# Expert loop of a two-layer decoder: fewer halved weight loads, eight fixed experts, a split first gather and a later sort

## The edit

Six things are changed. Only the loads for group 3 (positions 6 and 7), for group 25 and for the loop behind it are still halved; all others are one 2 MB load that waits for the complete gate/up of the group before. Eight experts are fixed instead of six, so that positions 6 and 7 don't need the order table; the early four-expert groups are 4 and 6 instead of 3 and 5. The first gather makes the slots of groups 0 and 1 together, three quarters of it from the high parts first and then from the low ones, the fourth quarter as in later gathers. The sort's matmuls follow group 0's gate/up, and its tables and the weighted one-hots of group 0 follow on VectorE. The gather of group 1 in the middle of group 0 is gone. In the loop at the end, the one-hots of the next iteration are made in its first group, behind the weighted one-hots, and no longer at the end of its second.

```diff
@@ -56,11 +56,13 @@
 OVER = 32
 NCOL = NJ * NE + 1
 NOBLK = NJ * NE
-FIXED = 6
+FIXED = 8
+RESIDENT = 6
 SLOTS = 7
 SHARED_AT = (10, 14)
-SIZES = [0 if g in SHARED_AT else 4 if g in (3, 5, 8, 13, 19, 25) else 2 for g in range(26)]
+SIZES = [0 if g in SHARED_AT else 4 if g in (4, 6, 8, 13, 19, 25) else 2 for g in range(26)]
 GROUPS = len(SIZES)
+HALVED = (3, 25)
 STARTS = [sum(SIZES[:g]) for g in range(GROUPS + 1)]
 TAIL = STARTS[GROUPS]
 IN_GROUP = [g for g in range(GROUPS) for _ in range(SIZES[g])]
...
@@ -321,7 +334,10 @@
             def load(name, src):
                 sp.dma_start(unit(name), src).then_inc(unit_sem[loaded_at[name][0]], 16)
 
-            def gate_up(L, p, src, part):
+            def gate_up(L, p, src):
+                sp.dma_start(E(SLOT_OF[p])[:, 0:GU], src[:, 0:GU]).then_inc(S(f"gu{p // 2 % 4}_loaded_{L}"), 16)
+
+            def gate_up_half(L, p, src, part):
                 ks = slice(part * (GU // 2), part * (GU // 2) + GU // 2)
                 sp.dma_start(E(SLOT_OF[p])[:, ks], src[:, ks]).then_inc(S(f"{GATE_UP[part]}{p // 2 % 4}_loaded_{L}"), 16)
 
...
@@ -361,21 +376,31 @@
 
             def expert_loop(L):
 
-                sp.wait_ge(S("sorted_mm"), L + 1)
-                down(L, 4, experts_d[L, 4])
-                sp.wait_ge(S("ordered"), L + 1)
-                for q in range(FIXED, TAIL, 2):
+                for q in range(RESIDENT, TAIL, 2):
                     ps = range(q, q + 2)
-                    es = [sp.value_load(order[0:1, L, p:p + 1], min_val=0, max_val=NE - 1) for p in ps]
-                    for p, e in zip(ps, es):
-                        sp.wait_ge(S(f"gu_front_{L}"), FREED_BY[p] + 1)
-                        gate_up(L, p, chosen(L, e), 0)
-                    for p, e in zip(ps, es):
-                        sp.wait_ge(S(f"gu_mm_{L}"), FREED_BY[p] + 1)
-                        gate_up(L, p, chosen(L, e), 1)
-                    for p, e in zip(ps, es):
+                    if q == FIXED:
+                        sp.wait_ge(S("ordered"), L + 1)
+                    if q < FIXED:
+                        weights = [experts_d[L, p] for p in ps]
+                    else:
+                        weights = [chosen(L, sp.value_load(order[0:1, L, p:p + 1], min_val=0, max_val=NE - 1)) for p in ps]
+                    if IN_GROUP[q] in HALVED:
+                        for p, w in zip(ps, weights):
+                            sp.wait_ge(S(f"gu_front_{L}"), FREED_BY[p] + 1)
+                            gate_up_half(L, p, w, 0)
+                        for p, w in zip(ps, weights):
+                            sp.wait_ge(S(f"gu_mm_{L}"), FREED_BY[p] + 1)
+                            gate_up_half(L, p, w, 1)
+                    else:
+                        for p, w in zip(ps, weights):
+                            sp.wait_ge(S(f"gu_mm_{L}"), FREED_BY[p] + 1)
+                            gate_up(L, p, w)
+                    if q == RESIDENT:
+                        sp.wait_ge(S("sorted_mm"), L + 1)
+                        down(L, 4, experts_d[L, 4])
+                    for p, w in zip(ps, weights):
                         sp.wait_ge(S(f"down_mm_{L}"), 2 * FREED_BY[p] + 2)
-                        down(L, p, chosen(L, e))
+                        down(L, p, w)
                 sp.wait_ge(S("table"), L + 1)
                 n = sp.value_load(tab[0:1, L, 0, TABLE - 1:TABLE], min_val=NITER_MIN, max_val=NITER_MAX)
                 with sp.Fori(0, n) as i:
...
@@ -581,14 +604,28 @@
                                        oh[:, c, :], j == 0 and c == 0, j == 1 and c == TC - 1)
                     m.then_inc(S(f"gather_mm_{L}"), 1)
 
-                def exact_gather(b, j, bank_no):
-
-                    for kk in range(4):
-                        k = 4 * j + kk
+                def first_gather():
+
+                    banks = (6, 5, 7)
+
+                    def part(q, x, c, first):
+                        for kk in range(2):
+                            k = 2 * q + kk
+                            m = mm(PS[:, banks[q], kk * 2 * P:(kk + 1) * 2 * P], x[:, c, k * P:k * P + P], oh[:, c, :],
+                                   first and kk == 0, x is x_lo and c == TC - 1 and kk == 1, True)
+                        return m
+
+                    for q in range(3):
                         for c in range(TC):
-                            m = mm(PS[:, bank_no, kk * P:kk * P + P], x_res[:, c, k * P:k * P + P],
-                                   oh[:, c, own(b)].bitcast(F32), c == 0, c == TC - 1)
-                    m.then_inc(S(f"gather_mm_{L}"), 1)
+                            part(q, x_hi, c, c == 0)
+                    pe.wait_ge(S("x_lo"), 2 * L + 1)
+                    for q in range(3):
+                        part(q, x_lo, 0, False)
+                    pe.wait_ge(S("x_lo"), 2 * L + TC)
+                    for q in range(3):
+                        part(q, x_lo, 1, False).then_inc(S(f"gather_mm_{L}"), 1)
+                    pe.wait_ge(S(f"gathered_{L}"), 2)
+                    gather(3, 5)
 
                 def scatter(c):
 
@@ -614,7 +651,8 @@
                 router(1)
                 residual(0, 1)
                 residual(1, 0)
-                residual(1, 1)
+                for _ in range(2):
+                    mm(bank(7), cst[:, C_AI:C_AI + P], x_res[:, 1, half(1)], True, True)
 
                 pe.wait_ge(S("picked"), TC * (L + 1))
                 for c in range(TC):
@@ -627,9 +665,9 @@
                     m = mm(PS[:, 4, 2 * P:3 * P], selb[:, cc, :, :].rearrange("p a e -> p (a e)"), ones_b,
                            cc == 0, cc == TC - 1)
                 m.then_inc(S("rank_mm"), 1)
-                pe.wait_ge(S("first_onehot"), L + 1)
-                exact_gather(0, 0, 6)
-                exact_gather(0, 1, 5)
+                residual(1, 1)
+                pe.wait_ge(S(f"onehot_{L}"), 1)
+                first_gather()
 
                 def overflow():
                     pe.wait_ge(S("over"), 1 * L + 1)
...
@@ -660,17 +698,11 @@
                             nc.tensor.transpose(PS[:, 4, 0:P], mrep.rearrange("p c e -> p (c e)"), ident)
                             nc.tensor.transpose(PS[:, 4, P:2 * P], w8.rearrange("p c e -> p (c e)"), ident
                                                 ).then_inc(S("rank_t_mm"), 1)
-                        if first and k == KC // 2:
-                            sort()
                         if k == KC // 2:
-                            for j, n in loads:
+                            for j, n in rests:
                                 pe.wait_ge(S(f"gu_rest{j}_loaded_{L}"), n)
-                        if first:
-                            pe.wait_ge(S(f"gathered_{L}"), k // (KC // 2) + 1)
-                        elif b == 0 and k % 2 == 0:
+                        if b == 0 and k % 2 == 0:
                             pe.wait_ge(S(f"gathered_{L}"), it * 4 + max(k // 2 + 1, 3 if own_gather else 1))
-                        elif second and k == 0:
-                            pe.wait_ge(S(f"gathered_{L}"), 4)
                         for s, slot in enumerate(slots):
                             r = b * P + s * rows
                             m = mm(PS[s * rows:s * rows + rows, 6, :], xg[:, k, r:r + rows],
@@ -679,14 +711,10 @@
                             m.then_inc(S(f"gu_front_{L}"), 1)
                     m.then_inc(S(f"gu_mm_{L}"), 1)
                     if first:
-                        pe.wait_ge(S(f"onehot_{L}"), 1)
-                        exact_gather(1, 0, 4)
-                        exact_gather(1, 1, 5)
+                        sort()
                     else:
                         pe.wait_ge(S(f"y_out_{L}"), g * 2)
                     if next_gather:
-                        if second:
-                            pe.wait_ge(S("x_lo"), 2 * L + TC)
                         pe.wait_ge(S(f"onehot_{L}"), it + 2)
                         gather(0, 4)
                         gather(1, 5)
@@ -704,18 +732,19 @@
                     m.then_inc(S(f"turn_h_{L}"), 1)
                     if not first:
                         scatter(1)
-                    pe.wait_ge(S(f"weighted_{L}"), g + 1)
-                    for c in range(TC):
-                        m = nc.tensor.transpose(PS[:, 7, (2 + c) * P:(3 + c) * P], ohw[:, c, :], ident)
-                    m.then_inc(S(f"turn_mm_{L}"), 1)
-
+                    def turn_weights():
+                        pe.wait_ge(S(f"weighted_{L}"), g + 1)
+                        for c in range(TC):
+                            m = nc.tensor.transpose(PS[:, 7, (2 + c) * P:(3 + c) * P], ohw[:, c, :], ident)
+                        m.then_inc(S(f"turn_mm_{L}"), 1)
+
+                    if not first:
+                        turn_weights()
                     for j, n in loads:
                         pe.wait_ge(S(f"down{j}_loaded_{L}"), n)
                     if shared:
                         arrived(pe, f"sh2_{L}")
```

(105 more changed lines are left out.)

## The computation

```python
scores = sigmoid(xt @ router_w); choice = scores + router_b
# keep the 4 best of 8 groups, then the 8 best experts of each token
w = scores[chosen] / sum * ROUTED_SCALE
for e in experts:                      # D_MODEL 1024, D_EXPERT 256
    xs = xt[tokens of e]
    hdn = silu(xs @ w_gate[e]) * (xs @ w_up[e])
    acc[tokens of e] += (hdn @ w_down[e]) * w
out = acc + (silu(xt @ s_gate) * (xt @ s_up)) @ s_down
x = layer_norm(DN_ALPHA * x + out, ln_g, ln_b)
x = x + (p @ ple_w) * sigmoid(x @ ple_gate_w)
```

## Baseline

| | us |
|---|---|
| median of 3 runs | 1283.33 (1281.8 to 1286.61) |
| the profiled execution, its own time | 1281.91 |
| its span in the trace | 1280.1 |
| PE busy | 1190.5 (93%) |
| VectorE (DVE) busy | 407.8 (32%) |
| ScalarE (ACT) busy | 259.2 (20%) |
| moved by DMA | 461.68 MB, mean 361 GB/s |
| DMA share and rate from 290 to 510 us | 1.01, 421 GB/s |

### One profiled run, no edit

The page is one execution under the profiler, slowest core; times in us unless marked ns, Lnnn a source line. Parts: engine busy times, 40 slices in busy tenths (PEclk is TensorE's granted clock), DMA queues, the critical chain, the costliest instruction groups (busy, mean ns, idle before and its releaser), DMA issues.

```text
span 1280.1 us, 15826 instructions
## 1 busy us (share of the span) xinstructions
PE 1190.5 (93%) x5998; PEld 614.1 (48%) x5998; DVE 407.8 (32%) x1100; ACT 259.2 (20%) x465; POOL 0.7 (0%) x9
## 2 busy tenths in 40 slices
PE   7998999969999999599999998999699999997898
PEld 6866544424455444244545555444344444443344
DVE  4656232222222222224311244322122223222151
ACT  1512221101122122012312421111111121111121
POOL 0000000000000000000000000000000000000000
PEclk9999999979999999799999998999899999999899
DMA  9955899999999999999722366999999999999980
GB/s 367 419 209 225 342 403 419 421 420 421 421 420 421 421 420 421 422 421 421 293 107 99 114 279 282 405 418 420 421 421 421 421 421 421 420 420 421 421 334 33
DMA packets 65021, 461.68 MB, mean 361 GB/s; under 512 B 7345, under 2 KB 7858, under 8 KB 9394
## 3 DMA queue, kind: packets, MB, share of 16 engines
q1 hardware_dynamic: 63792, 456.89, 86.4%
q10 hardware_dynamic: 1154, 3.79, 0.8%
HBM read 459.60 MB, written 1.05 MB: 360 GB/s over the span
## 4 chain that ended last, share of the span: by engine, by line
PE 68%; DMA 17%; SPq 10%; DVE 3%; issue 1%; DVEq 0%; ACT 0%
PE ps L457 65%; DMA weights<-in_experts 17%; SPq L326 6%; SPq L329 3%; PE ps L544 1%; SPq L369 1%; PE ps L703 1%; DMA weights<-in_win 1%; PE ps L709 1%; DVEq L1454 0%; DVE x_res L1240 0%; DVE stats L1494 0%; PE ps L841 0%; DVE sorting L1285 0%; DVE x_lo L1311 0%
## 5 line engine op out<-in xcount | busy, mean ns | idle before, releaser
L457 PE MATMUL ps<-weights,xT 128*64 128x512 f32 (+3 forms) x2080 | 518.0, 602 | 60.9 <-DMA weights<-in_experts 38.2
L457 PEld LDWEIGHTS ps<-weights,xT 128*64 128x64 f32 (+2 forms) x2080 | 181.2, 138 | 314.6 <-issue 299.7
L457 PE MATMUL ps<-weights,scratch 128*64 128x512 f32 (+2 forms) x1024 | 261.6, 597 | 0.7 <-DVE scratch L1399 0.7
L457 PE MATMUL ps<-scratch,xT 128*64 128x512 f32 (+2 forms) x384 | 153.0, 552 | 1.4 <-ACT xT L902 1.4
L1406 DVE SCALAR_TENSOR_TENSOR y_lo<-ps,slot_weight,y_hi 128x512 fp32r<-128x512 f32 x112 | 84.1, 751 | 157.3 <-ACT y_hi L902 157.3
L457 PEld LDWEIGHTS ps<-weights,scratch 128*64 128x64 f32 (+2 forms) x1024 | 82.3, 135 | 104.0 <-issue 103.4
L902 ACT ACTIVATE y_hi<-ps,slot_weight 128x512 fp32r<-128x512 f32 x112 | 77.0, 687 | 245.0 <-PE ps L457 245.0
L1396 DVE TENSOR_TENSOR scratch<-scratch,ps 128x256 f32<-128x256 f32 x56 | 23.6, 422 | 316.6 <-ACT scratch L902 316.6
L902 ACT ACTIVATE scratch<-ps 128x256 f32<-128x256 f32 (+2 forms) x68 | 26.8, 394 | 437.9 <-PE ps L457 434.6
L902 ACT ACTIVATE xT<-ps 128x512 f32<-128x512 f32 x132 | 78.5, 598 | 115.5 <-PE ps L457 96.3
L457 PE MATMUL ps<-onehot,x_hi 128*128 128x256 f32 x416 | 86.1, 289 | 0.0
(11 more groups left out here) (178 smaller groups left out, 724.2 us busy)
## 6 DMA issues: line engine op xcount, KB each, us to landing
weights<-in_experts SPq DMA_DIRECT2D x324, 1024.0 KB, 24.2
scratch<-in_experts SPq DMA_DIRECT2D x60, 1024.0 KB, 23.2
weights<-in_pgate SPq DMA_DIRECT2D x8, 1024.0 KB, 26.9
weights<-in_wkv SPq DMA_DIRECT2D x8, 1024.0 KB, 27.2
weights<-in_win SPq DMA_DIRECT2D x7, 1024.0 KB, 20.2
weights<-in_shared SPq DMA_DIRECT2D x6, 1024.0 KB, 10.3
weights<-in_wout SPq DMA_DIRECT2D x4, 1024.0 KB, 27.7
weights<-in_wq SPq DMA_DIRECT2D x4, 1024.0 KB, 26.5
```

The costliest lines, as they stand in the source:

```text
L457: return nc.tensor.matmul(out, lhsT, rhs, start=first, stop=last, skip_group_check=shared_bank)
```

## On the chip

The edit saved 1.7% of the run time.

The changed kernel takes 1262.95 us (1261.18 to 1264.09, 4 runs) against 1284.18 us (1281.8 to 1286.61, 4 runs) before: ratio 0.9833, 95% interval 0.981 to 0.9857, 21 us less where 9 were forecast, and outside the range of 1266 to 1283 us. In what follows times are compared by their ratio to runs of the kernel before on the same chip; 0.1% is 1.28 us.

What follows compares the result with a forecast made beforehand. The prediction took weight transfers at 421 GB/s to set the pace in both expert loops, with PE waiting. It summed 2 x (1.5 + 2.9) = 9 us, 1283.3 - 9 = about 1274.5 us, range 1266 to 1283 us.

Steps and rivals of the forecast that it cites:

- earlier loads at the start: Start of each expert loop: loads wait only for group 0's first half, so the channel resumes about 3 us earlier.
- late refills by whole loads: Around group 2: whole loads wait for a complete gate/up, so the channel runs dry once for 1 to 2 us.
- rate of whole loads: Weight transfers in both expert loops: 421 GB/s once running, with no gain forecast from larger loads.
- one-hots at the end: Loop's end: eight one-hots and their register loads delay the norm's statistics; without them about 2.9 us earlier per layer.
- first gap: Channel idle at the loop's start, about 4.4 us in the first layer; first half loads issued at 137.01 us.
- once running they stay at 421 GB/s: Both expert loops: transfers set the pace at 421 GB/s; time saved only before the channel is full or behind the last transfer.
- feared 22 us: Without halves the channel runs dry 3.65 us at three early four-expert groups in both layers: 1296 us; chance of slower 0.1.

Runs made afterwards that it cites:

- kernel without the filling products: Changed kernel without the two products that fill PE while it waits for the routing, last residual product back in its old place: 1263.68 us, ratio 0.985.

## Looking back

### Why the prediction was wrong

It forecast a faster kernel, and the kernel got faster, by 21 us instead of 9. The forecast added 1.5 us per layer at the start of the expert loop and 2.9 us at its end; the 1.5 us were 3 us won by earlier loads less 1 to 2 us lost because a whole load refills its slot later than a half. Taken apart like this, in us for both layers:

| step | forecast | measured |
|---|---|---|
| earlier loads at the start | 2 x 3 = 6 | 10.5 |
| late refills by whole loads | -2 x 1.5 = -3 | -4.9 |
| rate of whole loads | 0 | 8.2 |
| one-hots at the end | 2 x 2.9 = 5.8 | 7.6 |
| sum | 9 | 21.4 |

Two steps failed. The rate of the full channel was taken as fixed, which put 8.2 us at nothing, and the start was priced by its first gap alone, 4.5 us too low. The main cause of the measured gain is the start, 10.5 us of 21.

Each measured figure is the step from one kernel to the next: before, the new start alone, the one-hots moved as well, whole loads' waits with loads still cut in two, the changed kernel. So their sum must come out at the measured 1 - 0.9833 = 1.67%; it confirms none of them.

**The start of the loop: 6 us were forecast before the loss to late refills, and it is worth 10.5 us, both for the two layers together.** With the new start alone (all loads halved, the one-hots at the end where they were) the kernel took 0.9918 of the time before (0.9901 to 0.9935). The prediction saw one gap of the channel, ahead of the first loads, and shortened it by 3 us (the first loads went out 4.5 us earlier, at 132.49 instead of 137.01 us). It named the gather that now serves both groups, but did not price what falls away behind group 0's gate/up. There the kernel before had the gather for group 1, 3.84 us on PE, ahead of group 0's down products. PE's timeline, first layer, before:

```profile
129.19 1.94 PE L457 MATMUL ps<-weights,xT 128*64 128x512 f32 x8
...
137.89 3.84 PE L457 MATMUL ps<-onehot,x_res 128*128 128x128 f32 x32
...
142.51 3.65 PE L457 MATMUL ps<-weights,scratch 128*64 128x512 f32 x16 [0.34 <-DVE scratch L1399]
145.96 7.07 PE L457 MATMUL ps<-weights,xT 128*64 128x512 f32 x32
```

The change drops that, since the first gather serves both groups at the cost of the old gather for one (5.1 us from its first product to gate/up, where it was 5.4): group 1's gate/up starts at 141.84 instead of 145.96 us. From the start of group 0's gate/up to that of group 1's it is 13.6 instead of 16.8 us (16.8 with eight fixed experts alone, 17.2 with the second gather's products put back). The other 0.9 us is that the one-hots come earlier on VectorE, 122.36 instead of 123.24 us. No run tried that alone, and the executions of kernels with the new start differ at this place by up to 2 us among themselves.

All six slots are full then, and by the code each further load waits for a slot that PE frees, so PE's first groups feed the channel. The channel before, besides its gap at 131 to 137 us, ran at 380 to 393 GB/s in 145 to 155 us and at 329 GB/s in 165 to 170 us, losses which the prediction did not count as something to win. With the new start alone it ran at 421 GB/s there. By 200 us from the start of the execution the kernel before, the one with eight fixed experts alone and the one with the whole new start alone had moved:

```profile
DMA packets 9886, 66.15 MB, mean 331 GB/s; under 512 B 1217, under 2 KB 1474, under 8 KB 2242
```

```profile
DMA packets 9980, 66.82 MB, mean 334 GB/s; under 512 B 1229, under 2 KB 1486, under 8 KB 2254
```

```profile
DMA packets 9356, 68.55 MB, mean 343 GB/s; under 512 B 1161, under 2 KB 1418, under 8 KB 2186
```

At 421 GB/s the 0.67 MB more are 1.6 us, and the 2.40 MB are 5.7 us, of which 2.1 us is that group 0's gate/up began that much earlier in that execution (127.08 instead of 129.19 us).

Two runs show that both conditions, early loads and PE's shorter way, are needed. Eight fixed experts alone, added to the kernel before (with the early four-expert groups moved, which the code needs), took 0.9986 of its time (0.9972 to 1.0), 1.8 us less: the first loads went out at 132.65 us, and the channel fell to 394 GB/s in 145 to 160 us. The second gather's products, put back into the changed kernel with no reader, brought it from 0.9833 (0.981 to 0.9857) to 0.9905 (0.9888 to 0.9921) of the time before, 0.72% or 9.2 us: early loads again, but 344 GB/s in 145 to 160 us where the changed kernel has 426. In the changed kernel the early loads are worth 9.8 us (0.9909, 0.9882 to 0.9935, when they wait for the order table). So each part needs the other; their values do not add.

**The step "once running they stay at 421 GB/s" was wrong.** With 2 MB loads the full channel moves 425.1 GB/s. With every 2 MB load cut into two 1 MB loads that wait for the same events, it was 421.0 GB/s, and the kernel took 0.9897 (0.988 to 0.9915) of the time before instead of 0.9833, 0.64% or 8.2 us longer. At these rates, 3.146 MB of one expert take 7.48 us in three loads and 7.40 us in two, an estimate; 1% of the 390 us of transfers in each of two layers is 7.8 us and agrees with the 8.2. A whole load halves the number of loads and doubles the length of its packets, and no run separates the two. The Trainium skill, "DMA: Bandwidth & Descriptors", section "Bandwidth", gives a rate that rises with a transfer's size: 341 GB/s at 1 MB and 425 GB/s at 16 MB, for transfers that GpSimd issues. The direction agrees here, but 1 MB loads that SyncE queues one behind the other ran at 421 GB/s, and the step to 2 MB is 1%.

**The loss to late refills was seen, and its size is not contradicted.** The prediction took 1 to 2 us per layer for it. Halves that are refilled after half a gate/up, against the same halves refilled after the whole, gained 0.38%, 4.9 us in both layers (0.9859, 0.9843 to 0.9876, against 0.9897), about 2.5 us per layer; the two intervals allow about 1 to 4. In the changed kernel that shows as 318 GB/s in 165 to 170 us, 1.2 us of the channel, where the kernel with halved loads keeps 421:

```profile
165.00:170.00 5.00, 5.00 (x26) 2.53 (x24) 1.60 (x4) 0.38 (x1) 0.00 (x0) 1.00 0.89 318
```

```profile
165.00:170.00 5.00, 5.00 (x26) 2.58 (x24) 1.60 (x4) 0.38 (x1) 0.00 (x0) 1.00 1.02 421
```

Whole loads thus net 8.2 - 4.9 = 3.3 us, which is not clear of noise, since the kernel with all loads halved (0.9859) and the changed one (0.9833) have intervals that overlap. The feared 22 us, a dry channel at each early group of four, did not come: from 170 to 540 us the channel's share stays at 0.98 to 1.02.

**The term for the one-hots at the end was right.** 2.9 us per layer were forecast; from the last y_lo to the aggregate VectorE needs 2.9 instead of 5.6 us, 2.7 us less. Putting them back into the changed kernel cost 0.51%, 6.5 us in both layers (0.9884, 0.9865 to 0.9902), and between the two kernels with halved loads it was 7.6 us.

What stays open: why the second layer gains less. The profiled executions reach the loop's last group of four 6.9 us sooner in the first layer (532.40 instead of 539.33 us), but in the second, counted from the same step of PE in its mixer, only 4.2 us sooner. The first gather, which began 0.6 us earlier in the first layer (123.18 instead of 123.79 us), began 1.4 us later in the second, counted the same way. There the granted clock had fallen to 0.50 in 756 to 760 us and was 0.68 in 760 to 764, and the router's 16 products at 755.10 us took 3.17 instead of 2.00 us; that may be a part of it. Taking away the products that keep PE busy there gave no clear difference (0.985 of the time before, 0.9834 to 0.9867, against 0.9833). Also open is what the places of the four-expert groups and the later sort are worth by themselves, since no run changed either alone.

### What to carry to other kernels

Where a ring of buffers feeds a full channel, a load that may start earlier gains only as far as the engine that frees the next buffers gets there earlier too: read the channel's rate in short windows past the first gap, not only in the gap. What stands on that engine between two steps that free buffers is worth as much as the order of the loads. And before halving a load, weigh its price on a full channel (1% for 1 MB against 2 MB here) against the refill that it brings forward; halves should pay where the channel is about to run dry, and wholes elsewhere. The changed kernel halves the loads of groups 3 and 25 for that reason, but no run tried another choice, and whole loads against halves throughout came out only 3.3 us ahead, within the noise.

### What the runs showed of the hardware that was not expected

- A full channel that reads a share of 1.01 in both kernels still moved 1% more with loads of 2 MB than of 1 MB (425.1 against 420.8 GB/s): a share of 1 does not say that the rate is at its end.
- The chain that ended last went from 68% PE and 17% DMA to 88% PE and 5% DMA (the last line of the page after), though the channel is as full as before; the labels of the chain, with waits of up to 12.75 us called "issue", did not show what set the pace, the windows did.
- The granted clock of PE fell in the routing stage, and not at the same place in each execution. In the kernel without the filling products it was 0.50 in 116 to 118 us, ahead of the place of those products, and back at 1.00 in 122 to 126 us, when the gather ran. Before the change it was 0.59 in 124 to 128 us, in the gather itself, whose 32 products took 5.47 us, against 3.84 us for the same number later. In the second layer of the changed kernel it was 0.50 in 756 to 760 us. 0.50 is the level of 1.2 GHz, 1.00 that of 2.4, and 0.59 a mix of both. Each fall came after PE had waited for VectorE and ScalarE between short products, but in the first layer of the changed kernel the same waits (PE busy for 1.11 and 1.31 of 2 us in 112 to 114 and 114 to 116 us) were followed by no fall; what decides it stays open. The windows of the kernel without the filling products, PEclk third from the end:

```profile
116.00:118.00 2.00, 2.00 (x5) 1.17 (x5) 1.06 (x11) 1.35 (x2) 0.00 (x0) 0.50 1.02 430
...
122.00:126.00 4.00, 2.71 (x21) 2.65 (x22) 3.90 (x8) 0.00 (x0) 0.00 (x0) 1.00 1.07 453
```
